# Three constant matmuls behind each of three strip groups of a hybrid decoder layer

**Profiler page.** How to read it: one execution, slowest core, us unless ns; L and a number is a source line. 1 busy time by engine, 2 the same in 40 slices (tenths; PEclk the granted TensorE clock), 3 DMA queues, 4 the chain that set the end, 5 groups by cost and what they waited for, 6 DMA issues and landing times.

```text
span 1092.9 us, 19157 instructions
## 1 busy us (share of the span) xinstructions
PE 1024.5 (94%) x8204; PEld 679.0 (62%) x8204; DVE 333.7 (31%) x938; ACT 118.6 (11%) x281; POOL 6.2 (1%) x15
## 2 busy tenths in 40 slices
PE   6999999999999999998989898985999999999997
PEld 3768546666666666665656565653666665656564
DVE  1485834313132322131313131320313131313133
ACT  2113632000100000001000000000000000000002
POOL 0000001000000000000000000000000000000000
PEclk9899999999999999999999999997999999999999
DMA  9999949999999999999999999999999999999995
GB/s 375 400 423 388 391 163 410 410 428 416 436 426 436 427 434 429 434 429 434 429 434 429 434 429 434 430 433 425 421 431 426 437 428 435 428 425 426 427 427 215
DMA packets 30062, 450.59 MB, mean 412 GB/s; under 512 B 4488, under 2 KB 7228, under 8 KB 9276
## 3 DMA queue, kind: packets, MB, share of 16 engines
q1 hardware_dynamic: 28900, 447.56, 96.6%
q10 hardware_dynamic: 1112, 2.31, 0.6%
HBM read 448.39 MB, written 1.47 MB: 412 GB/s over the span
## 4 chain that ended last, share of the span: by engine, by line
PE 57%; DMA 39%; issue 2%; DVE 1%; SPq 0%; ACT 0%; DVEq 0%
DMA ring<-w_experts 37%; PE bank L1330 24%; PE bank L1413 13%; PE bank L1043 4%; PE bank L1286 3%; PE bank L1163 2%; PE bank L1277 2%; DMA ring<-w_head 2%; PE bank L1298 1%; PE bank L1092 1%; PE bank L1326 1%; PE bank L1106 0%; PE bank L1386 0%; PE bank L1117 0%; PE bank L1132 0%
## 5 line engine op out<-in xcount | busy, mean ns | idle before, releaser
L1330 PE MATMUL bank<-ring,late 128*64 128x256 f32 x4096 | 479.2, 382 | 31.8 <-DMA ring<-w_experts 17.4
L1330 PEld LDWEIGHTS bank<-ring,late 128*64 128x64 f32 x4096 | 286.6, 137 | 179.5 <-issue 29.8
L1413 PE MATMUL bank<-ring,late 128*64 128x256 f32 x2048 | 240.4, 386 | 15.5 <-DMA ring<-w_experts 15.5
L1413 PEld LDWEIGHTS bank<-ring,late 128*64 128x64 f32 x2048 | 143.5, 138 | 100.0 <-issue 26.2
L882 DVE TENSOR_TENSOR late<-bank,gates 64x256 f32<-64x256 f32 x128 | 54.0, 422 | 172.5 <-PE bank L1413 171.7
L902 DVE TENSOR_SCALAR late<-bank 128x256 f32<-128x256 f32 x64 | 27.1, 424 | 225.2 <-PE bank L1330 225.2
L895 DVE TENSOR_SCALAR late<-bank 128x512 f32<-128x512 f32 x32 | 22.1, 691 | 214.3 <-PE bank L1330 214.3
L572 ACT ACTIVATE late<-late 128x512 f32<-128x512 f32 x32 | 20.1, 630 | 503.6 <-DVE late L895 503.6
L1277 PEld LDWEIGHTS bank<-late,x_rows 128*128 128x128 f32 x544 | 62.0, 192 | 7.0 <-issue 6.2
L1277 PE MATMUL bank<-late,x_rows 128*128 128x128 f32 x544 | 65.2, 278 | 0.0
L1286 PE MATMUL bank<-late 128*128 128x256 f32 x256 | 59.4, 385 | 0.0
(11 more groups left out here) (179 smaller groups left out, 432.5 us busy)
## 6 DMA issues: line engine op xcount, KB each, us to landing
ring<-w_experts SPq DMA_DIRECT2D x72, 4096.0 KB, 29.1
ring<-w_experts SPq DMA_DIRECT2D x42, 2048.0 KB, 29.6
ring<-w_head SPq DMA_DIRECT2D x36, 1024.0 KB, 18.0
ring<-w_experts SPq DMA_DIRECT2D x12, 1024.0 KB, 8.7
late<-bias_lines SPq DMA_DIRECT2D x2, 1024.0 KB, 21.7
x_rows<-x SPq DMA_DIRECT2D x2, 512.0 KB, 4.7
gates<-b_ada_row SPq DMA_DIRECT2D x2, 512.0 KB, 18.5
ring<-w_kv SPq DMA_DIRECT2D x2, 512.0 KB, 18.5
```

What stands on the lines that cost most here:

```text
L1330: last = pe.matmul(to[half * SLOTS:(half + 1) * SLOTS, c * QW:(c + 1) * QW], xT_e[:, e // 2 % 2, k, odd * SLOTS:(odd + 1) * SLOTS], ring[: ...
L1413: last = pe.matmul(to[rows * SLOTS:(rows + 1) * SLOTS, :], actT[:, blk * P + part * SLOTS:blk * P + (part + 1) * SLOTS], ring[:, n % RING, ...
```

**Timings so far.**

| stretch, us | TensorE busy, us | granted clock | DMA share |
|---|---|---|---|
| 20 to 22 | 1.19 of 2.00 | 1.00 | 1.01 |
| 24 to 26 | 1.19 of 2.00 | 1.00 | 1.04 |
| 26 to 27.5 | 1.38 of 1.50 | 1.00 | 1.00 |
| 30 to 32.2 | 1.65 of 2.20 | 0.50 | 1.00 |
| 36 to 38 | 2.00 of 2.00 | 0.50 | 0.99 |
| 38 to 40 | 2.00 of 2.00 | 0.99 | 1.02 |
| 150 to 165 | 13.60 of 15.00 | 1.00 | 0.38 |
| 165 to 200 | 34.53 of 35.00 | 1.00 | 1.02 |

**Reference program.**

```python
sc = jax.nn.silu(c)
mod = sc @ w_ada[l] + b_ada[l]
shift_a, scale_a, gate_a, shift_f, scale_f, gate_f = jnp.split(mod, 6, axis=-1)
h = rmsnorm(x, g_attn[l]) * (1 + scale_a) + shift_a
proj = h @ w_in[l] + b_in[l]          # q, k, v of two attention groups
...                                   # block attention, sliding-window attention
x = x + gate_a * (o @ w_out[l] + b_out[l])
h = rmsnorm(x, g_ffn[l]) * (1 + scale_f) + shift_f
x = x + gate_f * moe_ffn(h, ...)      # 32 experts, 4 per row
return rmsnorm(x, g_final)
```

**Change tried.**

`keep_clock(n)` now issues n matmuls where it issued 4n, and the calls that were there have their numbers multiplied by four, so they issue what they did. New is one call of three matmuls into bank 7, behind each of the strip groups 1, 2 and 3.

```diff
             def keep_clock(n, spare):
 
-                for j in range(4 * n):
+                for j in range(n):
                     pe.matmul(spare[:, j % 4 * P:(j % 4 + 1) * P], earlier[:, :], ident[:, :], start=True, stop=True)
...
-            keep_clock(1, bank[6])
+            keep_clock(4, bank[6])
             mod_strips(0)
             pe.wait_ge(line_copied, 1)
-            keep_clock(1, bank[7])
+            keep_clock(4, bank[7])
...
             for i in range(1, 4):
                 mod_total(i - 1)
                 mod_strips(i)
+                keep_clock(3, bank[7])
             mod_total(3)
-            keep_clock(2, bank[7])
+            keep_clock(8, bank[7])
```

**Predicted.** The prediction took TensorE's chain to set the pace where the change acts. Gains of 1.0, 0.8, 1.3 and 1.06 us less a 0.1 loss made 4.1 us, giving 1093.5 us, between 1089.0 and 1098.5.

**Effect.** The edit hardly moved the run time (-0.36%).

The changed kernel took 1090.52 us (median; 1089.57 to 1093.02) beside 1096.05 us for the kernel before (1091.3 to 1097.91): a ratio of 0.9964, 95% interval 0.9949 to 0.9979. The medians are 5.5 us apart; the ratio stands for a gain of about 3.9 us, with an interval from 2.3 to 5.6 us. The profiled execution took 1089.91 us with a span of 1088.2 us, 4.7 us under that of before.

The account below looks back on a forecast made before the run.

Parts of the forecast that it names:

- step on the clock: Before the change, clock averages 0.56 from 27.5 to 30 us, then 0.50 until about 38 us; that stretch can be gained.
- the sum of the forecast's terms: From the last strips through the first projection: gains of 1.0, 0.8, 1.3 and 1.06, loss of 0.1; 4.1 us.
- the 16 constant instructions: Ahead of the first projection: they take 2.3 us in place of 3.62, a gain of 1.3.
- the projection: The first projection takes about 13.8 us, as the next of the same shape, in place of 14.87, a gain of 1.06.
- the last strips: The last eight strip matmuls take 1.0 us in place of 2.02, a gain of 1.0.
- the filled waits would hold the full clock: At the copy waits behind the second to fourth strips: constant matmuls hold the full clock through the fourth strips.
- the first two fills delay TensorE: At the first two copy waits: fills exceed them by 0.06 to 0.1 us, vanishing in the 0.39 us weight wait.
- two copy waits and the wait for weights together: Two copy waits of 0.81 us and one of 0.39 for weights come close together; behind them the clock falls.
- the gain at the head reaches the end: From head to experts: an earlier TensorE starts the long expert stream earlier by as much, so the gain reaches the end.

**Why the prediction was right, and where its step on the clock was wrong.**

**The main cause.** In some executions of the kernel before, TensorE's clock falls to half (0.50, that is 1.2 of 2.4 GHz) at about 27.5 us, behind two waits of 0.81 us for VectorE's copies and a third of 0.39 us for weights, and does not come back until about 38 us. The three constant matmuls behind each strip group fill the copy waits, and the clock keeps its level. Profiled executions show it directly: of four whose copy waits were open (the kernel before twice, and twice with 24 more rounds of strips, copy and total behind its head) the clock fell at the head in two; of five with all three groups filled it fell in none, though these waited 0.20 to 1.45 us for the last weights. These are few, but the times agree: 27 of 50 executions of the kernel before took more than 1093.1 us, and none of 22 of the changed kernel did. Repetition points the same way: 24 more rounds with a copy wait of 0.81 us and a second wait of 0.38 us each ran at a mean clock of 0.51 and took 162.6 us (32.28 to 194.92 us); with the fill behind each strip group the same rounds ran at 1.00 and took 103.4 us (30.89 to 134.29 us). But the unfilled rounds were entered with the clock already at half, and the filled ones at the full clock.

**The forecast of the time (1093.5 us, or 4.1 us less)** came out, in part by luck. The changed kernel took 1090.52 us, 3.0 under the forecast; the forecast started from 1097.6 us, the median of three runs, where ten runs gave 1096.05. The ratio of 0.9964 is 3.9 us, and the sum of the forecast's terms was 4.08 us in the two recorded executions. Single terms were off by up to 0.3: the 16 constant instructions and the start of the projection took 2.04 us where 2.3 were reckoned, the projection 14.05 where 13.8 were, the last strips 1.14 where 1.0 were.

**That the filled waits would hold the full clock** was right: 1.00 in every stretch from 24 to 32.2 us of the changed kernel, though it waited 1.45 us for the last weights in that execution. The wait was longer than before because the first strips had run faster in that execution (16 instructions in 2.54 us, 3.44 before); in another execution of the changed kernel it was 0.20 us. The forecast had the first two fills delay TensorE by 0.06 to 0.1 us each and the delay vanish in that wait; there was hardly a delay to vanish, as the strip groups begin 3.72 us apart with the fill (17.82, 21.54 and 25.27 us) and without it (18.88, 22.60 and 26.32). Both kernels run their last strips from about 27.77 us on.

**That the clock falls in the kernel before, as a fixed price, was the step that failed.** The prediction took one recorded execution for the kernel. A second execution of the same unchanged kernel kept the clock at 1.00 and began the projection at 32.70 us in place of 36.05, with hardly any difference in TensorE's work ahead of it. So the fill gains nothing in an execution in which the clock stands, and about 3.3 to 4.2 us in one in which it falls (the two executions are 4.18 us apart at the first gather of the experts, 3.27 us at the end). The measured times bear that out:

| kernel | median us in three sessions | share of executions above 1093.1 us |
|---|---|---|
| before | 1096.05; 1093.39; 1092.31 | 7 of 10; 12 of 23; 8 of 17 |
| changed | 1090.52; not run; 1091.22 | 0 of 10; not run; 0 of 12 |
| filled behind the second and third strips | not run; 1091.05; not run | not run; 1 of 12; not run |
| filled behind the fourth strips only | not run; 1092.06; not run | not run; 4 of 12; not run |

The line at 1093.1 us was drawn afterwards, just above the slowest execution of the changed kernel (1093.05 us). The fastest executions of the kernel before (1089.44 us) and of the changed one (1089.57 us) are alike, though they come from different sessions; side by side in the third session they are 1089.72 and 1089.85 us. In the second session the 12 executions of the kernel before above 1093.1 us have a mean time of 1094.6 us and a mean clock of 0.986, the 11 below it 1091.1 us and 0.991. The fall that was recorded, about 10 us at or near half clock in a span of 1092.9 us, is worth 0.0047 of the mean clock, and the two groups differ by 0.005. For a single execution the mean clock proves nothing: with the second and third strips filled, an execution that held 1.00 through the head and took 1089.65 us has 0.986 too.

An estimate then takes the gain as the share of executions that fall times the price of a fall, with the 3.5 us between the two groups. It gives 1.8 us for the second session (12 of 23), where the kernel with the second and third strips filled measured 0.9984, or 1.7 us; 1.6 us for the third (8 of 17), where the changed kernel measured 0.9991 (0.9977 to 1.0004), or 1.0 us; and 2.5 us for the first (7 of 10), where 0.9964 is 3.9 us, with an interval from 2.3 to 5.6 us. So the clean sum of 4.1 us, which puts a fall into every execution, came close to the first ratio by luck: most executions of that session lay in the upper group, and some 1.4 us came from elsewhere or from the scatter of ten runs.

The Trainium skill's page "TensorE: Matmul & The Clock Gate" says in its part on the clock gate that the gate's window runs freely and does not begin with the kernel, so that one kernel shows different numbers of slow matmuls from run to run. The two executions of the unchanged kernel differ from run to run as that says, with 36.05 and 32.70 us at the same instruction; that the place of the window was the reason, no run here shows.

**Which waits matter** is shown only in part. The prediction named two copy waits and the wait for weights together, and nothing measured speaks against that. A simpler account, tried afterwards, laid it on the copy waits alone, and that fell: 24 rounds with a copy wait of about 0.8 us each and no other wait ran at 1.00 for 89 us. With a second wait of 0.38 us in each round the mean was 0.51, but that the two waits together bring the clock down rests on one place in those rounds, where the clock rose and was at half again within a round; whether a clock already low would rise under the copy wait alone was not run. The fill behind the second and third strips left 1 of 12 executions above 1093.1 us and that behind the fourth alone 4 of 12, which is too few runs to tell the two apart.

**That the gain at the head reaches the end** was right: with 40 more constant matmuls the projection began at 41.58 us and the kernel took 1099.64 us, 8.58 and 8.59 us more than the kernel with the second and third strips filled, timed in the same session.

What stays open: only the executions with a profile show where their clock fell, so that all those above 1093.1 us fell at this place is inferred from times and mean clocks. What decides whether the clock falls is open as well: of the four profiled executions with open copy waits, the two that fell had the longer waits for the last weights (0.39 and 1.54 us, against 0.32 and 0.35), which is a hint and no more. The mean clock also moves by falls later on, in the part of the experts (0.95 from 600 to 800 us in the first profile of the kernel before), and the highest times of the first session (1097.3 to 1097.9 us) lie some 6 us above the fastest, more than this fall explains.

**What to carry to other kernels.**

One profile is one execution: where a clock falls in it, profile the unchanged kernel again before putting a price on the fall, and look for a band of times whose lower end the change doesn't move. Several short waits close together were followed by half the clock in some executions here (copy waits of 0.81 us and a wait of 0.39 us for weights), where rounds with the copy waits alone kept it full for 89 us; constant matmuls that just fit such a wait cost nothing where the clock would have stood (89.28 us for 24 rounds with and without them). In this kernel, whose head is TensorE's and whose stream of weights waits for it, 8.58 us added there were 8.59 us at the end.

**What was not expected of the hardware.**

- A TensorE that idled 0.81 us in each round of 3.72 us (19.5 of 89 us in 24 rounds) kept the full clock for 89 us, which it had when it entered them.
- Entered at half the clock, rounds with a copy wait of 0.81 us and a second wait of 0.38 us kept the clock low: a mean of 0.51 over 167 us, with TensorE busy 138.31 us of them. It rose once, at about 126 us, and the next total ran at half clock again.
- A wait of 1.45 us for weights, with the copy waits ahead of it filled, did not bring the clock down in the changed kernel; a wait of 1.54 us behind unfilled copy waits came just ahead of a fall in another.
